# Expert rows of a mixture-of-experts block: combined by accumulating scatter DMAs instead of store, gather and add

## Chip, cores and metric

One core of one Trainium2 chip runs the whole block in one launch. The metric is the device time of one launch in microseconds. TensorE (PE) multiplies matrices, VectorE (DVE) and ScalarE (ACT) work on rows, GpSimd (POOL) does small work and issues the indirect DMAs, SyncE (SP) issues most of the plain ones.

## What is computed

A transformer block on 512 tokens of width 1024 (fp32): modulation from a conditioning vector, four parallel mixers (short convolution, pooling, neighbourhood attention, Fourier), a projection and a residual. Then a routed feed-forward with 16 experts of hidden width 512, two experts per token, both from one group of four, and a final norm. What the change touches is the last part:

```python
h2 = rms_norm(x, norm2_g) * (1 + sc2) + sh2
# gates[token, expert]: the two chosen sigmoid scores, divided by their sum; 0 elsewhere
for e in range(N_EXPERTS):
    he = silu(h @ w1[e]) * (h @ w3[e])
    y = y + gates[:, e:e + 1] * (he @ w2[e])
x = x + g2 * y
return rms_norm(x, final_g)
```

## The kernel before

Every engine has its own instruction list, written by hand; order between engines is by semaphores (`wait_ge`, `then_inc`). Precision near fp32 is reached by splitting each operand into a high part (cast to fp32r) and a low part (the rest) and making three matmuls of it.

**Up to about 230 us** the first half of the block runs: the modulation's weights stream in, then projections and mixers. The residual rows x1 (512 x 1024, four tiles of 128 tokens) stay on chip.

**Routing, about 230 to 300 us.** Tile by tile the second norm gives h2, which ScalarE's queue stores to memory (store_h2, L1515), and x1, turned round, gives the router's scores. A chain of small VectorE instructions picks two experts per token (L1942 to L1986). Each pair (token, expert) gets a rank within its expert. A block is 128 slots of one expert; if an expert has more than 128 tokens, it goes on in extra blocks from number 16 on (here there are none: 32 loads of 2 MB and 32 of 1 MB are 16 blocks). One-hot matmuls on TensorE turn (expert, rank) into `idx`, the token in each slot of each block (L1142 to L1154; `index`, L1993). `overflow_blocks` (L2010) does it for the extra blocks. An empty slot has an index past the last row, which the gather leaves out. `combine_terms` (L2108) computes, per token, its two slots (`slot_idx`) and gates (`gate`), and which of them lie in the last block.

**The expert loop, about 300 to 590 us.** Per block s: GpSimd gathers the block's rows of h2 (`gather`, L760); TensorE transposes them (`rows_in`), multiplies by w1 and w3 (`hidden1`, `hidden3`, 24 matmuls each) and by w2 in two halves of 512 columns (`expert_out0`, `expert_out1`, 12 each), the w2 part of block s-1 between those of block s. ScalarE makes the high parts of all weights, VectorE the low parts. VectorE's `expert_rows` (L2073) takes the result out of PSUM, times the modulation row g2, into `ysb`, two buffers; ScalarE's queue stores a finished buffer to the scratch tensor `expert_rows` in memory (`store_rows`, L1583), 128 rows of 4 KB. SyncE issues the weights, two buffers for each of w1, w3 and w2, each load as soon as TensorE has done with the buffer: w1 of block s waits for `hidden1` of block s-2 (L581), w3 and the halves of w2 likewise.

**The tail.** The last block's rows don't go through memory: TensorE spreads them to their tokens by a one-hot matmul (`last_hot`, L1293 to L1303). All others are fetched by token: when the store of the last but one block has landed, GpSimd issues eight indirect gathers (L790), two for each tile of tokens. VectorE adds them to x1 times their gates (`add_rows`, L2147), four pairs of instructions of 1024 columns, placed between `gated(last)`, `low_hidden` (the low part of the hidden rows, which TensorE's last matmuls need), `expert_rows` and the steps of the last block (L2194 to L2216). `add_last` adds the last block's part, and `result` makes the final norm. SyncE stores the output in eight pieces.

The scratch rows of blocks that may not be used are filled with zeros early (L549, 4.6 MB).

Of the kernel before, what the change touches and what calls it, by code (L numbers as in the profile page):

```python
# [34 lines left out]
P = 128  # L35
D = 1024
N = 512
# [34 lines left out]
def build(nc, x, c, ctx, c_ctx, ada_w, ada_b, norm1_g, norm2_g, w_in, conv_w, pool_w, pool_scale,  # L72
# [3 lines left out]
    y_dram = nc.dram_tensor("expert_rows", (NB * P, D), F32, kind="Internal").ap()  # L76
# [4 lines left out]
    with stack:  # L81
# [84 lines left out]
        xgT_0 = at("xgT_0", 180 * K1, [P, KD, P])  # L166

# [25 lines left out]
        in_last = at("in_last", cursor[1] + 256, [P, NT, 2])  # L193
        gate_last = at("gate_last", cursor[1] + 288, [P, NT, 2])
# [19 lines left out]
        slot_idx = small("slot_idx", [P, NT, 2], I32)  # L214
        gate = small("gate", [P, NT, 2])
        idx = small("idx", [P, NB], I32)
        idx1 = [small(f"idx1_{b}", [P, 8], I32) for b in range(2)]
        ints = small("ints", [1, 16], I32)
# [25 lines left out]
        slot = rt("slot", [P, NT, 2])  # L244
# [4 lines left out]
        hot_blk = rt("hot_blk", [P, NT * 2, OVER])  # L249
        hot_base = rt("hot_base", [P, NT * 2, 2, NE], BF16)  # L250
        hot_more = rt("hot_more", [P, NT * 2, 2, OVER], BF16)
# [5 lines left out]
        blk_last = rt("blk_last", [P, 1])  # L257
        blk_first = rt("blk_first", [P, NT, 2])
# [38 lines left out]
        tab_zero = sem("tab_zero")  # L297
        pads_ok = sem("pads_ok")
        zero_ok = sem("zero_ok")
# [81 lines left out]
        slots_ok = sem("slots_ok")  # L381

        idx1_ok = sem("idx1_ok")
        gather_go = sem("gather_go")
# [91 lines left out]
        def _(sp):  # L476
# [64 lines left out]
            for g in range(4):  # L541
# [6 lines left out]
            sp.wait_ge(zero_ok, 1)  # L548
            sp.dma_start(y_dram[(NE - 1) * P:, :].rearrange("(p b) (q n) -> p (b q) n", p=P, n=256),  # L549
                         zero[:].unsqueeze(1).to_broadcast([P, (OVER + 1) * 4, 256])).then_inc(stored, 16)  # L550
# [6 lines left out]
            sp.wait_ge(stored, 16)  # L557
# [74 lines left out]
            sp.wait_ge(stored, 16 + 32 * NT)  # L632
# [5 lines left out]
        def _(gp):  # L638
# [13 lines left out]
            gp.memset(tabpad[:], 0.0).then_inc(tab_zero, 1)  # L652

            gp.wait_ge(tab_zero, 1)
# [59 lines left out]
            gp.memset(zero[:], 0.0).then_inc(zero_ok, 1)  # L714
# [23 lines left out]
            gp.iota(tok[:], [[0, 1]], base=0, channel_multiplier=1, allow_small_or_imprecise_dtypes=True)  # L738
            gp.iota(tok_chunk[:].rearrange("p (t k) -> p t k", k=2), [[1, NT], [0, 2]], base=-(EMPTY // P),
# [31 lines left out]
            for i in range(NT * 2):  # L771
                ins = gp.tensor_scalar(hot_slot[:, i, :], iota_slot[:], rmod[:, i // 2, i % 2:i % 2 + 1], None,
                                       ALU.is_equal)
            ins.then_inc(hot_ok, 1)
            gp.wait_ge(idx_ok, 2)
# [6 lines left out]
            gp.wait_ge(slots_ok, 1)  # L782
            gp.wait_ge(y1_ok, n_pairs * 2 - 1)
            gp.sem_inc(gather_go, 1)
            gp.iota(iota_tok[:], [[1, N]], base=0, channel_multiplier=0, allow_small_or_imprecise_dtypes=True
                    ).then_inc(iota_ok, 1)
            gp.wait_ge(ysb_free[0], n_pairs * 16 + 16)
            gp.wait_ge(ysb_free[1], n_pairs * 16)
            gp.sem_inc(gather_go, 1)
            for t in range(NT):  # L790
                for k in range(2):
                    gp.indirect_dma_start(ygat[:, t, k, :], None, y_dram,
                                          bass.IndirectOffsetOnAxis(ap=slot_idx[:, t, k:k + 1], axis=0)
                                          ).then_inc(gat_in[t], 16)
# [5 lines left out]
        def _(pe):  # L800
# [347 lines left out]
            def overflow_index():  # L1148

                pe.wait_ge(hot_ok, 3)  # L1150
                for i in range(2 * NT):
                    m = pe.matmul(bank[6][:, 0:2 * OVER], hot_slot[:, i, :],
                                  hot_more[:, i].rearrange("p a b -> p (a b)"), start=(i == 0), stop=(i == 2 * NT - 1))
# [155 lines left out]
        def _(act):  # L1309
# [116 lines left out]
            def high_wout(i):  # L1426
# [3 lines left out]
                act.wait_ge(stored, 16)  # L1430
# [87 lines left out]

            act.wait_ge(x1_ok, 1)
# [5 lines left out]
            x1T_copy(0)  # L1525
            store_h2(0)
# [5 lines left out]
            x1T_copy(1)  # L1532
            store_h2(1)
# [4 lines left out]
            x1T_copy(2)  # L1538
            store_h2(2)
# [10 lines left out]
            store_h2(3)  # L1550
            row_copy(6)
# [31 lines left out]
            def store_rows(b, s):  # L1583

                act.wait_ge(y1_copied, s + 1)
                act.dma_start(y_dram[bass.ds(s * P, P), :], ysb[b][:]).then_inc(ysb_free[b], 16)

# [11 lines left out]
            def block_(b, s, i, prev, prev_i, store):  # L1599
# [8 lines left out]
                store_rows(b, store)  # L1608
# [4 lines left out]
            for b in range(2):  # L1613
                act.sem_inc(ysb_free[b], 16)
# [16 lines left out]
            with act.Fori(1, n_pairs - 1) as i:  # L1631
                block_(0, i * 2, i, i * 2 - 1, i - 1, i * 2 - 2)
                block_(1, i * 2 + 1, i, i * 2, i, i * 2 - 1)
            last = n_pairs * 2 - 1
            final = n_pairs - 1
            block_(0, last - 1, final, last - 2, n_pairs - 2, last - 3)
# [7 lines left out]
            store_rows(1, last - 2)  # L1644
            high_w3(1, 1)
            high_w2(1, last, final, 0)
            store_rows(0, last - 1)
# [613 lines left out]
```

## Time and profile before

| | us |
|---|---|
| median of 3 runs | 609.92 (608.38 to 611.19) |
| profiled execution | 612.55 |
| its span, first to last instruction | 610.8 |
| PE busy | 546.6 (89%) |
| DVE busy | 454.0 (74%) |
| ACT busy | 319.2 (52%) |
| POOL busy | 120.7 (20%) |
| DMA traffic | 171.50 MB, mean 281 GB/s |

The span is cut by the page into 40 slices of 15.27 us; a digit is the busy share in tenths. The DMA share is that of the packets' time on the core's 16 DMA engines; as packets overlap a little, it can stand above 1. In a group's line an idle time is what the engine waited before the instruction, and the name behind the arrow what ended the wait.

### The profile page before, as it was taken

How to read it: one execution, taken by the hardware profiler on the slowest of the kernel's cores; microseconds unless marked ns; L12 is line 12 of the kernel's file. 1: busy time of each engine (PE TensorE's matmuls, PEld its weight loads, DVE VectorE, ACT ScalarE, POOL GpSimd, SP SyncE). 2: the span in 40 equal slices, each digit the busy share in tenths (PEclk: the TensorE clock that was granted, in tenths of full speed). 3: DMA queues.
4: the chain of work that ended last, by engine and by line, in shares of the span. 5: the costliest groups of instructions: out<-in, count | busy, mean ns of one | idle time of the engine just before them, and what ended most of it. 6: DMA issues, size and time to landing. Idle time of an engine off the chain costs nothing.

```text
span 610.8 us, 7418 instructions
## 1 busy us (share of the span) xinstructions
PE 546.6 (89%) x2657; PEld 409.5 (67%) x2657; DVE 454.0 (74%) x580; ACT 319.2 (52%) x392; POOL 120.7 (20%) x123
## 2 busy tenths in 40 slices
PE   2889988999999999966999999999999999999860
PEld 2446843677676788733578788888888887877640
DVE  1358695545586545349779999999999999998687
ACT  4531141345425912254357688667768766767214
POOL 5001915333310600025211111001111101100510
PEclk9799998999999999986999999999999999999985
DMA  8999997268214700167789999999999999997543
GB/s 308 389 372 318 380 329 258 86 200 302 70 69 171 243 35 39 66 246 276 241 303 392 379 392 386 393 391 393 391 391 390 387 387 389 363 390 234 182 162 137
DMA packets 88809, 171.50 MB, mean 281 GB/s; under 512 B 5513, under 2 KB 18509, under 8 KB 88785
## 3 DMA queue, kind: packets, MB, share of 16 engines
q1 hardware_dynamic: 82498, 152.81, 70.1%
q10 hardware_dynamic: 2768, 9.97, 4.0%
q0 software_dynamic: 3520, 8.42, 3.8%
q8 instruction: 14, 0.23, 0.2%
q14 instruction: 9, 0.07, 0.0%
HBM read 158.58 MB, written 16.79 MB: 287 GB/s over the span
## 4 chain that ended last, share of the span: by engine, by line
PE 67%; DMA 14%; DVE 8%; ACT 4%; SPq 3%; issue 3%; POOL 0%; DVEq 0%; ACTq 0%; POOLq 0%
DMA ada<-in_ada_w 9%; PE psum L1195 4%; PE psum L1222 4%; PE psum L1197 4%; PE psum L1196 4%; PE psum L1224 4%; PE psum L1223 4%; PE psum L1207 3%; PE psum L1206 3%; PE psum L1205 3%; PE psum L920 3%; DMA w<-in_moe_w 3%; PE psum L922 3%; PE psum L921 3%; PE psum L1057 2%
## 5 line engine op out<-in xcount | busy, mean ns | idle before, releaser
L2058 DVE TENSOR_TENSOR w_lo<-w,w_hi 128x2048 fp32r<-128x2048 f32 x32 | 73.0, 2285 | 2.6 <-ACT w_hi L1574 2.6
L2047 DVE TENSOR_TENSOR w_lo<-w,w_hi 128x1024 fp32r<-128x1024 f32 (+2 forms) x30 | 68.4, 2282 | 0.0
L1574 ACT CAST w_hi<-w 128x2048 fp32r<-128x2048 f32 x32 | 60.4, 1919 | 10.8 <-DMA w<-in_moe_w 5.4
L1565 ACT CAST w_hi<-w 128x2048 fp32r<-128x2048 f32 x30 | 57.2, 1910 | 14.4 <-PE psum L1207 12.0
L2041 DVE TENSOR_TENSOR w_lo<-w,w_hi_a 128x2048 fp32r<-128x2048 f32 (+1 forms) x30 | 51.6, 1758 | 4.7 <-ACT w_hi_a L1561 4.7
L762 POOL COPY idx<-idx 128x1 int32 x14 | 12.6, 903 | 194.7 <-PE psum L1169 184.2
L1222 PE MATMUL psum<-w_hi,heT_hi 128*128 128x512 f32 x120 | 49.7, 414 | 0.8 <-DVE w_lo L2058 0.8
L1740 DVE SCALAR_TENSOR_TENSOR rows<-ada,cc,rows 128x512 f32<-128x512 f32 x48 | 41.6, 871 | 9.1 <-DMA ada<-in_ada_w 7.6
L1224 PE MATMUL psum<-w_hi,heT_lo 128*128 128x512 f32 x120 | 47.0, 392 | 0.0
L1196 PE MATMUL psum<-w_lo,xgT_hi 128*128 128x512 f32 x120 | 46.7, 389 | 0.0
L1223 PE MATMUL psum<-w_lo,heT_hi 128*128 128x512 f32 x120 | 46.7, 389 | 0.0
L1205 PE MATMUL psum<-w_hi,xgT_hi 128*128 128x512 f32 x120 | 46.7, 389 | 0.0
L1206 PE MATMUL psum<-w_lo,xgT_hi 128*128 128x512 f32 x120 | 46.7, 389 | 0.0
L1207 PE MATMUL psum<-w_hi,xgT_lo 128*128 128x512 f32 x120 | 46.7, 389 | 0.0
L1561 ACT CAST w_hi_a<-w 128x1024 fp32r<-128x1024 f32 x45 | 44.2, 1048 | 0.5 <-DMA w<-in_moe_w 0.5
L1597 ACT ACTIVATE sg<-psum 128x512 f32<-128x512 f32 x16 | 9.6, 599 | 56.0 <-PE psum L1197 50.0
L920 PE MATMUL psum<-hT_hi,win_hi 128*128 128x512 f32 x80 | 33.1, 414 | 3.5 <-DVE z L1808 1.5
L1195 PE MATMUL psum<-w_hi_a,xgT_hi 128*128 128x512 f32 x90 | 36.0, 400 | 0.0
L703 POOL TENSOR_TENSOR win_lo<-win,win_hi 128x1024 fp32r<-128x1024 f32 x10 | 24.3, 2432 | 58.9 <-ACT win_hi L1359 58.9
L1197 PE MATMUL psum<-w_hi_a,xgT_lo 128*128 128x512 f32 x90 | 35.1, 390 | 0.0
L922 PE MATMUL psum<-hT_hi,win_lo 128*128 128x512 f32 x80 | 31.4, 392 | 0.0
L921 PE MATMUL psum<-hT_lo,win_hi 128*128 128x512 f32 x80 | 31.2, 390 | 0.0
(338 smaller groups left out, 1214.3 us busy)
## 6 DMA issues: line engine op xcount, KB each, us to landing
w<-in_moe_w SPq DMA_DIRECT2D x32, 2048.0 KB, 13.8
w<-in_moe_w SPq DMA_DIRECT2D x32, 1024.0 KB, 13.8
ada<-in_ada_w SPq DMA_DIRECT2D x12, 2048.0 KB, 18.1
win<-in_w_in SPq DMA_DIRECT2D x8, 1024.0 KB, 14.5
expert_rows<-ysb ACTq DMA_DIRECT2D x15, 512.0 KB, 6.3
expert_rows<-zero SPq DMA_DIRECT2D x1, 4608.0 KB, 18.4
wout<-in_w_out SPq DMA_DIRECT2D x4, 1024.0 KB, 5.0
x<-in_x SPq DMA_DIRECT2D x2, 1024.0 KB, 9.6
```

The lines of the kernel that those rows point to most:

```text
L1195: pe.matmul(bank[2][:], xgT_hi[:, k, :], w_hi, start=(k == 0), stop=False)
L1196: pe.matmul(bank[2][:], xgT_hi[:, k, :], w1_lo[b][:, k, :], start=False, stop=False)
L1197: m = pe.matmul(bank[2][:], xgT_lo[:, k, :], w_hi, start=False, stop=(k == KD - 1))
L1205: pe.matmul(bank[3][:], xgT_hi[:, k, :], w3_hi[:, k, :], start=(k == 0), stop=False)
L1206: pe.matmul(bank[3][:], xgT_hi[:, k, :], w3_lo[b][:, k, :], start=False, stop=False)
L1207: m = pe.matmul(bank[3][:], xgT_lo[:, k, :], w3_hi[:, k, :], start=False, stop=(k == KD - 1))
L1222: pe.matmul(bank[5 + half][:], heT_hi[b][:, k, :], w2_hi[:, k, hs], start=(k == 0), stop=False)
L1223: pe.matmul(bank[5 + half][:], heT_hi[b][:, k, :], w2_lo[b][:, k, hs], start=False, stop=False)
L1224: m = pe.matmul(bank[5 + half][:], heT_lo[b][:, k, :], w2_hi[:, k, hs], start=False, stop=(k == KF - 1))
L1574: act.copy(w2_hi[:, :, hs], w2_sb[b][:, :, hs]).then_inc(w2_hi_ok[half], 1)
L2047: v.tensor_tensor(w3_lo[b][:, ks, :], w3_sb[b][:, ks, :], w3_hi[:, ks, :], ALU.subtract).then_inc(w3_lo_ok, n)
L2058: v.tensor_tensor(w2_lo[b][:, :, hs], w2_sb[b][:, :, hs], w2_hi[:, :, hs], ALU.subtract).then_inc(w2_lo_ok[half], 1)
```

## The change

Each slot gets its gate. `expert_rows` multiplies a row not by g2 alone but by g2 and the slot's gate, and instead of being stored the 128 rows are added in memory, by an indirect DMA with an add, to a copy of the residual (`sum_rows`, 512 rows and 128 spare ones). Empty slots now have index 512 + p, a spare row of their own. Since an accumulating DMA must not run beside another to the same rows, each scatter waits until the one of the previous block has landed. At the end the four tiles are read back by plain loads and the last block's part (still by the one-hot matmul, its gate already in it) is added.

```diff
 # memory
-    y_dram = nc.dram_tensor("expert_rows", (NB * P, D), F32, kind="Internal").ap()
+    acc_dram = nc.dram_tensor("sum_rows", (N + P, D), F32, kind="Internal").ap()
 # SyncE
-            sp.wait_ge(zero_ok, 1)
-            sp.dma_start(y_dram[(NE - 1) * P:, :]..., zero[:]...to_broadcast([P, (OVER + 1) * 4, 256])).then_inc(stored, 16)
...
+            sp.wait_ge(ysb_free[0], n_pairs * 16 + 16)
+            for t in range(NT):
+                sp.dma_start(x1[:, t, :], acc_dram[t * P:(t + 1) * P, :]).then_inc(gat_in[t], 16)
 # GpSimd, early: zeros to the spare rows, two DMAs of 64 rows
+            for b in range(2):
+                gp.dma_start(acc_dram[N + b * P // 2:N + (b + 1) * P // 2, :]..., zero[hp, :]...).then_inc(ysb_free[b], 16)
 # GpSimd, routing: one-hots of the slot, fp32 instead of bf16 (hot_mod)
-                ins = gp.tensor_scalar(hot_slot[:, i, :], iota_slot[:], rmod[...], None, ALU.is_equal)
+                ins = gp.tensor_scalar(hot_mod[:, i, :], iota_slot[:], rmod[...], None, ALU.is_equal)
 # GpSimd, loop
+            def scatter(b, s, landed):
+                gp.wait_ge(y1_copied, s + 1)
+                gp.tensor_copy(idx2[b][:, 0:1], idx[:, bass.ds(s, 1)]).then_inc(idx2_ok, 1)
+                gp.wait_ge(idx2_ok, s + 1)
+                gp.sem_inc(gather_go, 1)
+                gp.wait_ge(ysb_free[1 - b], landed)
+                gp.sem_inc(gather_go, 1)
+                gp.indirect_dma_start(acc_dram, bass.IndirectOffsetOnAxis(ap=idx2[b][:, 0:1], axis=0), ysb[b][:], None,
+                                      bounds_check=N + P - 1, oob_is_err=True, compute_op=ALU.add).then_inc(ysb_free[b], 16)
+            def next_gate(b, s):
+                gp.tensor_copy(gs1[b][:], gslot[:, bass.ds(s, 1)]).then_inc(gs_ok, 1)
...
-            with gp.Fori(1, n_pairs) as i:
+            with gp.Fori(2, n_pairs) as i:
                 for b in range(2):
                     gather(b, i * 2 + b)
+                    scatter(b, i * 2 + b - 4, (i - 1 + b) * 16)
+                    next_gate(b, i * 2 + b - 2)
+            last = n_pairs * 2 - 1
+            scatter(0, last - 3, n_pairs * 16 - 16)
+            next_gate(0, last - 1)
+            scatter(1, last - 2, n_pairs * 16)
+            next_gate(1, last)
+            scatter(0, last - 1, n_pairs * 16)
...
-            for t in range(NT):
-                for k in range(2):
-                    gp.indirect_dma_start(ygat[:, t, k, :], None, y_dram, ...slot_idx[:, t, k:k + 1]...)
 # TensorE: overflow index and the gate of every slot in one product, 40 columns, fp32
-                    m = pe.matmul(bank[6][:, 0:2 * OVER], hot_slot[:, i, :], hot_more[:, i]..., ...)
+                    m = pe.matmul(bank[6][:, 0:2 * OVER + NB], hot_mod[:, i, :], hot_more[:, i, :], ...)
 # ScalarE
+            def store_x1(t):
+                act.dma_start(acc_dram[t * P:(t + 1) * P, :], x1[:, t, :]).then_inc(acc_in, 16)
...          (called for t = 0, 1, 2 ahead of store_h2(t), for t = 3 behind store_h2(3))
-            def store_rows(b, s): ...   (and its calls)
 # VectorE, index(): an empty slot's index is at most 512 + p (tokn)
-                link(v.tensor_tensor(idx_f[:, b0:b1], idx_f[:, b0:b1], bank[6][:, 0:w], ALU.add))
+                link(v.scalar_tensor_tensor(out=idx_f[:, b0:b1], in0=idx_f[:, b0:b1], scalar=tokn[:, 0:1],
+                                            in1=bank[6][:, 0:w], op0=ALU.min, op1=ALU.add))
 # VectorE, overflow_blocks(): gates moved here out of combine_terms(); the one-hot of the block has 24 columns
 # instead of 8, hot_more holds 8 + 8 + 24 fp32 columns instead of 8 + 8 in bf16
+                pick(wsel[:], prob[:]...)
+                link(v.tensor_tensor(den[:], wsel[:, :, 0:1], wsel[:, :, 1:2], ALU.add))
+                link(v.reciprocal(den[:], den[:]))
+                link(v.tensor_tensor(gate[:], wsel[:], wide(den[:], [P, NT, 2]), ALU.mult))
...
 # VectorE, expert_rows()
+                    v.wait_ge(gs_ok, s + 1)
-                v.tensor_tensor(ysb[b][:, cs_], bank[5 + half], rows[:, G2, cs_], ALU.mult)
+                v.scalar_tensor_tensor(out=ysb[b][:, cs_], in0=bank[5 + half], scalar=gs1[b][:, 0:1],
+                                       in1=rows[:, G2, cs_], op0=ALU.mult, op1=ALU.mult)
 # VectorE, the rest of combine_terms(), add_rows() and the three gate_last instructions go; the tail becomes
             gated(last)
             low_hidden(1, last)
             expert_rows(1, last, final, 0)
             low_last(0)
             expert_rows(1, last, None, 1)
             low_last(1)
             v.wait_ge(gain_in, 32)
+            for t in range(NT):
+                add_last(t, 0)          # waits for gat_in[t]; a plain add, 512 columns
+            for t in range(NT):
+                add_last(t, 1)
+                if t >= 2:
+                    result(t - 2)
             result(2)
             result(3)
```

## Rows read from the trace of the kernel before

**Rows 1.** The page: busy tenths of TensorE and DMA in 40 equal slices.

```profile
PE   2889988999999999966999999999999999999860
DMA  8999997268214700167789999999999999997543
```

**Rows 2.** By stage: window, us, busy per engine (x instructions), clock, DMA share, GB/s.

```profile
200.00:260.00 60.00, 59.83 (x323) 46.94 (x322) 28.95 (x42) 23.14 (x45) 10.04 (x12) 1.00 0.25 92
400.00:440.00 40.00, 39.96 (x187) 32.58 (x187) 38.43 (x27) 27.11 (x23) 3.75 (x4) 1.00 1.05 393
```

**Rows 3.** DMA queues and stores, 350 to 530 us: packets, MB, share; KB, us to landing.

```profile
q1 hardware_dynamic: 30795, 61.78, 93.3%
q10 hardware_dynamic: 1440, 5.24, 7.2%
q0 software_dynamic: 1473, 2.84, 4.2%
expert_rows<-ysb ACTq DMA_DIRECT2D x10, 512.0 KB, 6.3
```

**Rows 4.** Loads of w1 (L582) and w3 (L587): issue, then us to landing.

```profile
L582 SPq DMA_DIRECT2D w<-in_moe_w x1: 382/382/382, 332.6 to 332.6; - x1
DMA to landing us min/median/max: 9.7/9.7/9.7
...
L582 SPq DMA_DIRECT2D w<-in_moe_w x1: 2367/2367/2367, 530.3 to 530.3; - x1
DMA to landing us min/median/max: 17.7/17.7/17.7
...
L587 SPq DMA_DIRECT2D w<-in_moe_w x1: 2438/2438/2438, 535.2 to 535.2; - x1
DMA to landing us min/median/max: 18.2/18.2/18.2
```

**Rows 5.** Timeline, ScalarE: start, us, instruction, [idle before <-releaser].

```profile
553.76 1.91 ACT L1565 CAST w_hi<-w 128x2048 fp32r<-128x2048 f32 x1 [1.11 <-PE psum L1207]
```

**Rows 6.** Timeline, GpSimd in one block of the loop.

```profile
395.97 0.86 POOL L762 COPY idx<-idx 128x1 int32 x1 [15.17 <-PE psum L1169]
```

**Rows 7.** Timeline, the overflow index before the loop.

```profile
295.44 0.35 PE L1152 MATMUL psum<-hot_more,hot_slot 128*128 128x16 bf16 x8
295.64 0.60 ACT L1597 ACTIVATE sg<-psum 128x512 f32<-128x512 f32 x1 [5.92 <-PE psum L1177]
295.65 1.07 PE L1169 MATMUL psum<-ident,xg 128*128 128x128 f32 x8
295.83 0.17 DVE L1997 TENSOR_SCALAR idx_f<-psum 128x8 f32<-128x8 f32 x1 [2.64 <-PE psum L1152]
296.56 7.03 PE L1183 MATMUL psum<-w,xgT 128*128 128x512 f32 x16
```

**Rows 8.** Timeline of the tail, first part.

```profile
565.28 0.34 ACTq L1586 DMA_DIRECT2D expert_rows<-ysb  x1
...
570.67 2.94 POOL L792 DMA_INDIRECT ygat<-expert_rows,slot_idx  x1 [5.54 <-DMA expert_rows<-ysb]
...
579.54 2.61 DVE L2150 SCALAR_TENSOR_TENSOR x<-ygat,gate,x 128x1024 f32<-128x1024 f32 x2 [3.55 <-DMA ygat<-expert_rows,slot_idx]
...
582.93 1.20 PE L1285 MATMUL psum<-w_hi,heT_lo 128*128 128x512 f32 x4 [3.44 <-DVE heT_lo L2063]
...
588.50 0.69 DVE L2079 TENSOR_TENSOR ysb<-psum,rows 128x512 f32<-128x512 f32 x1 [1.00 <-PE psum L1285]
```

**Rows 9.** Timeline of the tail, last part.

```profile
593.12 4.04 DVE L2161 SCALAR_TENSOR_TENSOR x<-psum,gate_last,x 128x512 f32<-128x512 f32 x6
...
595.22 1.06 ACT L1659 ACTIVATE ygat<-x 128x1024 f32<-128x1024 f32 x1 [5.38 <-DVE x L2161]
...
597.68 0.29 ACT L1661 ACTIVATE st<-st,eps 128x1 f32<-128x1 f32 x1
...
606.91 1.41 DVE L2171 SCALAR_TENSOR_TENSOR ygat<-x,st,fing 128x512 f32<-128x512 f32 x2
```

More of the change, by code:

```diff
@@ L192, in build @@
         iota_slot = at("iota_slot", cursor[1], [P, P], BF16)
-        in_last = at("in_last", cursor[1] + 256, [P, NT, 2])
-        gate_last = at("gate_last", cursor[1] + 288, [P, NT, 2])
+        gslot = at("gslot", cursor[1] + 352, [P, NB])
+        tokn = at("tokn", cursor[1] + 256, [P, 1])
+        gs1 = [at(f"gs1_{b}", cursor[1] + 448 + 32 * b, [P, 1]) for b in range(2)]
         idx_last = at("idx_last", cursor[1] + 320, [P, 1])
@@ L217, in build @@
         idx1 = [small(f"idx1_{b}", [P, 8], I32) for b in range(2)]
+        idx2 = [small(f"idx2_{b}", [P, 8], I32) for b in range(2)]
         ints = small("ints", [1, 16], I32)
@@ L713, in _ @@
             gp.wait_ge(ada_dve, 8)
-            gp.memset(zero[:], 0.0).then_inc(zero_ok, 1)
+            link(gp.memset(zero[:], 0.0))
+            for b in range(2):
+                hp = slice(b * P // 2, (b + 1) * P // 2)
+                gp.dma_start(acc_dram[N + b * P // 2:N + (b + 1) * P // 2, :].rearrange("p (q n) -> p q n", n=256),
+                             zero[hp, :].unsqueeze(1).to_broadcast([P // 2, 4, 256])).then_inc(ysb_free[b], 16)
             gp.memset(z[:, :, 0:1], 0.0)
@@ L776, in _ @@
+            def next_gate(b, s):
+                gp.tensor_copy(gs1[b][:], gslot[:, bass.ds(s, 1)]).then_inc(gs_ok, 1)
+            gp.wait_ge(idx_ok, 3)
+            for b in range(2):
+                next_gate(b, b)
+            for b in range(2):
+                gather(b, 2 + b)
+            gp.wait_ge(acc_in, 16 * NT)
             gp.wait_ge(route_ok, 1)
             n_pairs = gp.value_load(ints[0:1, 8:9], min_val=0, max_val=OVER // 2) + NE // 2
-            with gp.Fori(1, n_pairs) as i:
+            with gp.Fori(2, n_pairs) as i:
@@ L1429, in high_wout @@
                 act.wait_ge(d_ok, 1)
-                act.wait_ge(stored, 16)
+                for b in range(2):
+                    act.wait_ge(ysb_free[b], 16)
                 act.copy(wout_hi[:, 2 * i:2 * i + 2, :].rearrange("p k n -> p (k n)"),
@@ L1525, in _ @@
             x1T_copy(0)
+            store_x1(0)
             store_h2(0)
@@ L2145, in _ @@
             block_(0, last - 1, last - 2, n_pairs - 2, last - 3)
-            def add_rows(t):
-                v.wait_ge(gat_in[t], 32)
-                for k in range(2):
-                    link(v.scalar_tensor_tensor(out=x1[:, t, :], in0=ygat[:, t, k, :], scalar=gate[:, t, k:k + 1],
-                                                in1=x1[:, t, :], op0=ALU.mult, op1=ALU.add))
             def low_last(half):
@@ L2160, in add_last @@
                 v.wait_ge(ytok_ok, NT * half + t + 1)
-                ins = v.scalar_tensor_tensor(out=x1[:, t, hs], in0=tok_bank(t, half), scalar=gate_last[:, t, 0:1],
-                                             in1=x1[:, t, hs], op0=ALU.mult, op1=ALU.add)
+                if half == 0:
+                    v.wait_ge(gat_in[t], 16)
+                ins = v.tensor_tensor(x1[:, t, hs], tok_bank(t, half), x1[:, t, hs], ALU.add)
                 if half == 1:
@@ L2187, in _ @@
             low_w2(1, last, 1)
-            link(v.tensor_tensor(gate_last[:], gate[:], in_last[:], ALU.mult))
-            link(v.tensor_tensor(gate[:], gate[:], gate_last[:], ALU.subtract))
-            link(v.tensor_tensor(gate_last[:, :, 0:1], gate_last[:, :, 0:1], gate_last[:, :, 1:2], ALU.add))
             v.wait_ge(iota_ok, 2)
@@ L2194, in _ @@
             gated(last)
-            add_rows(0)
             low_hidden(1, last)
-            add_rows(1)
             expert_rows(1, last, final, 0)
```

104 lines of the change are left out of this document (33 added, 71 removed).

## The prediction

> **What bounds the kernel now.** I read the page first: the span's forty slices [rows 1]. From slice 21 on, where the expert loop runs, TensorE and the DMA line both stand at 9. The table by stage says it more sharply [rows 2]: in 400 to 440 us TensorE is busy 39.96 of 40 us and the DMA share is 1.05. So two resources are full at once (VectorE, 38.43 of 40, isn't far), and TensorE's average of 89% over the span hides it. The reader is to see that TensorE sets the pace: one block (an expert, 72 matmuls of 512 columns) per 17.97 us (197.7 us from a w1 load of block 4 to that of block 15, eleven blocks [rows 4]).
>
> The question is how much room the DMA engines have. Shares by queue over ten blocks [rows 3]: weights (q1) 93.3%, stores of expert rows (q10) 7.2%, gathers (q0) 4.2%, together 104.7%, which is what "full" looks like here (packets overlap a little). Then I followed one load of each kind through the loop [rows 4]. A w1 load issued at 332.6 lands after 9.7 us, the one issued at 530.3 after 17.7. The lag grows by some 0.7 us a block: the DMA engines need about half a microsecond more per block than TensorE. The last w1 lands at 548.0. The last w3 lands at 535.2 + 18.2 = 553.4 [rows 4], and ScalarE starts to cast it at 553.76 [rows 5]: 0.4 us in hand. As each load is issued one block time and a little before it is used, w1 at 332.6 had some 9 us in hand. From here on each microsecond of DMA work that is added before 553 us delays the end by a microsecond, less those 0.4.
>
> The tail is a chain on VectorE and GpSimd [rows 8, 9]. The store of block 14's rows is issued at 565.28, GpSimd's gathers begin when it has landed (570.67), VectorE waits for them until 579.54 and adds a pair, and only behind it comes low_hidden, for which TensorE waits 3.44 us (to 582.93). After TensorE's last matmul come the other four add_rows pairs and the final norm.
>
> **1. Loop: store becomes accumulating scatter.** Removed per block: one store of 512 KB on ScalarE's queue, 7.2% of 180 us / 1.047 / 10 = 1.24 us of full DMA time. Added: a scatter of all 128 rows of 4 KB (rows of an expert that has fewer tokens go to spare rows, so they are moved too). The software queue moved 2.84 MB in 4.2% of 180 us, 7.22 us of full time, 2.54 us per MB [rows 3]; 0.524 MB cost 1.33 us if a row that is added cost what a row that is copied costs. But an add has to read its destination as well: two reads and a write in place of a read and a write. No row of before shows such a packet. Below, it costs 1.33 us (the add is free). Above, I take the 6.3 us from issue to landing of a store [rows 3], as if the engines did nothing else meanwhile. I take twice the copied row, 2.67 us, because it is nearest to the queue's own row with the bytes counted twice. 13 such transfers (the stores of blocks 0 to 12) stand before 553 us; the last two come in the tail. 13 x (2.67 - 1.24) = +18.6 us, less the 0.4 in hand = **+18.2** (ends +1.2 - 0.4 = +0.8 and 13 x 5.06 - 0.4 = +65).
>
> The Trainium skill ("Collectives: The Full Stack", on the bandwidth ceiling and the fold count) says that a DMA add emits two read descriptors for each write on the same ring, so that such a step ran at half the rate of a copy. No run so far shows it here; by it the term would also be two passes.
>
> What else the loop gains or loses is covered. GpSimd's new instructions (a copy of the index, a copy of the gate, 0.86 us each, one more indirect issue) fall into the 15.17 us in which it waits for the next block [rows 6]; past that they would delay gathers. ScalarE loses one issue. VectorE's product with the gate, 0.71 (1.41/2, the final norm's) against 0.69 us for 512 columns [rows 8, 9], adds almost nothing to a block in which it is free 0.8 of 18 us [rows 2]. The new waits: GpSimd waits in a scatter for the previous block's scatter, behind it stand the next gather and gate copy; VectorE waits for the gate column and for the buffer, which is written again more than a block time after it was filled. All hidden while a scatter lands within about 15 us.
>
> **2. Before the loop.** (a) TensorE's eight matmuls of the overflow index become fp32 with 40 columns; they were bf16, 0.35 us for eight, right between plain1 and the transposes [rows 7]. The eight fp32 transposes beside them take 1.07; a true fp32 matmul of this kernel is recorded as two passes (16 records for 8 in plain3, 7.03 us at 512 columns). Two passes of 1.04 = 2.1, so +1.7 us, on TensorE's path and, since loads of w3 and w2 are triggered from it, on the DMA stream too. Ends: 0 (if DMA work runs on meanwhile) and +3.5 (half a plain3). (b) The gates are computed ahead of the overflow matmul, five small operations and larger one-hots, some 2 us of VectorE; it waits 2.64 us there for TensorE [rows 7], so 0, and 2 us if that cover went. After it, five small operations fewer. (c) Four stores of x1, 2.1 MB: the DMA share in 200 to 260 us is 0.25 [rows 2], so three are free; the fourth is issued behind the last h2 store, and 0.52 MB at 393 GB/s could push first loads by 1.3 us, under a ScalarE that waits 5.92 us at 295.64 [rows 7]: 0, ends 0 and +1.3. (d) The 4.6 MB of zeros become 0.5 MB from GpSimd's queue; nothing on the chain waits for the old one and TensorE is the work that hides it: 0, ends -1 and +1 (two issues ahead of GpSimd's padding).
> Sum: **+1.7**.
>
> **3. The tail**, on the clock of before. low_hidden follows the first half's cast at once, so TensorE loses its wait of 3.44: block 15's last rows are ready at 588.50 - 3.44 = 585.1, and with the casts (2.06 us) VectorE is free at 587.1 instead of 590.5 (593.12 less a pair of add_rows, 2.61). Then eight plain adds at 0.67 (4.04/6) and four results of 1.62 (1.41 and a reciprocal), no add_rows (four pairs, two of them after 590). Tile 0 is summed at 590.5; square, table load and root take 595.22 to 597.97 [rows 9], 2.86 us with a hand-over, so result 0 runs 593.4 to 595.0, one add 595.6, results 1 to 3 to 600.5. Before it was 608.3. **-7.8**. What is late next is VectorE itself. The reload needs cover: rows of block 14 ready 565.2, the scatter of 13, eight us earlier, landed near 569, the scatter of 14 issued near 570, landed by 581 (twice the 5.4 us from the store's issue to the first gather), SP loads tile 0 in some 3 us: 584, needed at 587.1 [rows 8]. Ends: -10 (the last half's matmuls no longer held up either) and -2 (reload 6 us late).
>
> **The sum:** 18.2 + 1.7 - 7.8 = +12.1 us. The profiled execution took 612.55 (span 610.8 and 1.75 around it); the median of the runs is 609.92, 2.6 less. On the median: 622.0 us, its own range 612 to 632.
>
> **The rivals.**
> A. *The add is free.* The destination is read in memory and the engines' time is set by the side of the on-chip memory, whose bytes are the same as for a store. For: nothing in the trace shows that reads from memory, rather than the on-chip side, limit the rate, and the store, whose rows are 4 KB, is the cheapest per MB (2.36 us). Against: q10, q0 and q1 all cost 2.4 to 2.6 us per MB, into the chip or out of it [rows 3], so it looks like time of the engine. Then 13 x 0.09 - 0.4 + 1.7 - 7.8 = -5.3: **604.6, faster**. It decides below 1.74 us per scatter. The Trainium skill ("DMA: Bandwidth & Descriptors", where 436 GB/s comes from) puts the ceiling at the ports of SBUF; by that rule the second read costs nothing. The trace's 393 GB/s stays under that ceiling and doesn't settle it.
> B. *The add is dear*: packets of an engine wait for their own read before the write, three to four times a copied row. 13 x (4.0 - 1.24) = 35.9, total +29.4: 639; at four times +46: 656. For: reads and writes of one row depend on each other. Against: eight rows per engine can overlap.
> C. *Between*, 1.5 passes (2.0 us): 9.9 - 0.4 + 1.7 - 7.8 = +3.4: 613.
> D. *Scatter chain sets the tail.* The two last scatters run one after the other and then the reload; from 11 us each on it decides. At 18 us each tile 0 comes at 601 instead of 587: +14 on top, 636. For: a store takes 6.3 us under load, and an add more. Against: the weights are in by then.
> That the change doesn't do what it says (weights late anyway) would show as A.
>
> **How the numbers follow.** Forecast 40%, A 25%, B 20%, C 8%, D 7%. The range 602 to 645 holds the forecast, A, C, D and the lower half of B. 0.5% (about 3 us) is what a measurement can tell: faster is A and a little of C, 0.27; within, most of what is left near 610, 0.08; slower 0.65.
>
> **What would show it.** Right: the loop's DMA share stays at 1.05 while TensorE falls to some 90% from the fifth block or so, with ScalarE's casts waiting for w; block time 19.6 to 20 us (18.0 + 0.5 + 1.43); w1's landing lag reaches 18 us by about 410 us; no wait of TensorE for heT_lo in the tail; tail from the last w3 cast (553.76) to the end 47 to 50 us against 57. Wrong: TensorE still full until the last block and q0's share near 11% (A); q0's share over 25% (B); DVE's first add of the tail waiting for a DMA (D); the overflow matmuls under 1 us.

## The result and the profile after

| | before | after |
|---|---|---|
| median of the runs side by side, us | 610.36 (608.38 to 611.19, 4 runs) | 619.14 (618.07 to 622.39, 4 runs) |
| span of the profiled execution, us | 610.8 | 618.3 |
| DMA traffic, MB | 171.50 | 167.32 |

The change makes the kernel slower: ratio 1.0158, 95% interval 1.011 to 1.0206. Predicted were 622.0 us (range 602 to 645) and slower at 65%; against the medians the change costs 8.8 us where 12.1 were forecast. The changed kernel moves fewer bytes and is slower all the same.

The page of the changed kernel: the busy tenths of TensorE and DMA, and the first line of the chain that ended last, by engine.

```profile
PE   2789989899999999966999999998898998999991
...
DMA  8999988342124702288689999999999999999653
...
PE 51%; DMA 26%; DVE 8%; SPq 7%; ACT 5%; issue 3%; POOL 1%; DVEq 0%; POOLq 0%; ACTq 0%
```

In [rows 1] TensorE's line holds 9 from slice 21 to the tail; here 8s stand in it while DMA stays at 9. On the chain that ended last DMA has 26% now and had 14% in the page of before; of these, loads of expert weights are 14%, and were 3%.

By stage (window, us, busy per engine, clock, DMA share, GB/s), against [rows 2]:

```profile
360.00:400.00 40.00, 40.00 (x194) 32.76 (x194) 38.42 (x30) 30.58 (x27) 18.35 (x11) 1.00 1.05 365
400.00:440.00 40.00, 36.30 (x169) 29.04 (x168) 33.99 (x24) 25.80 (x22) 13.90 (x10) 1.00 1.05 369
480.00:520.00 40.00, 37.41 (x175) 30.16 (x174) 35.22 (x26) 27.35 (x24) 19.01 (x13) 1.00 1.05 367
```

The first window is still full; from 400 us on TensorE is busy 36.3 of 40 us. The clock is granted in full and the DMA share is the same 1.05, but the rate is 369 GB/s where it was 393: the same busy time moves less. The DMA queues from 350 to 530 us say why (packets, MB, share; KB, us to landing), against [rows 3]:

```profile
q1 hardware_dynamic: 28667, 57.51, 86.1%
q0 software_dynamic: 2880, 8.24, 19.1%
...
sum_rows<-ysb,idx POOLq DMA_INDIRECT x10, 9.9
```

q10 (the stores) is gone; q0 has gone from 2.84 to 8.24 MB and from 4.2% to 19.1%: 4.5 times the time for 2.9 times the bytes. The weights' queue has its share pressed from 93.3% to 86.1%. The waits of 320 to 560 us (us in all, times, longest) show who pays:

```profile
ACT w_hi L1593 <- DMA w<-in_moe_w: 18.6, 7, 3.7
...
ACT w_hi_a L1589 <- DMA w<-in_moe_w: 5.4, 5, 1.7
```

ScalarE's casts wait for weights 24.0 us in all. The loads behind it (w1, then w3: issue, us to landing), against [rows 4]:

```profile
L579 SPq DMA_DIRECT2D w<-in_moe_w x1: 593/593/593, 389.3 to 389.3; - x1
DMA to landing us min/median/max: 18.7/18.7/18.7
...
L584 SPq DMA_DIRECT2D w<-in_moe_w x1: 3127/3127/3127, 394.6 to 394.6; - x1
DMA to landing us min/median/max: 21.0/21.0/21.0
```

w1's lag has reached 18.7 us at 389 us; before, the load of 386 us landed after 11.8, and a lag of 18.7 was reached only at 512. The loads of w1 come every 17.7 us up to 389 us and every 19.65 us from there to the last at 546.5.

Three cuts through the span show where the 7.5 us are: the rank's one-hot just ahead of the routing matmuls, the last w3 cast [rows 5], the end. The one-hot starts 2.0 us later than before (279.23 against 277.19), the stretch from it to the last w3 cast takes 293.2 in place of 276.6 us (+16.6), and the rest 45.9 in place of 57.0 us (-11.1). The start of the timeline's middle stretch, against [rows 7]:

```profile
279.23 1.39 DVE L2007 TENSOR_SCALAR hot_slot<-iota_slot,rank 128x128 bf16<-128x128 bf16 x8
...
297.47 1.87 PE L1172 MATMUL psum<-hot_more,hot_mod 128*128 128x40 f32 x16
...
299.38 0.17 DVE L2015 TENSOR_SCALAR idx_f<-psum 128x8 f32<-128x8 f32 x1 [3.85 <-PE psum L1172]
```

Here 1.5 of the 16.6 us are: the fp32 matmuls of overflow and gates take 1.87 us where 0.35 stood ([rows 7]; one-hot to index 20.15 against 18.64 us). The other 15.1 us are the loop's. The tail, against [rows 8, 9]:

```profile
572.40 1.91 ACT L1593 CAST w_hi<-w 128x2048 fp32r<-128x2048 f32 x1 [1.89 <-DMA w<-in_moe_w]
...
587.69 2.31 POOL L786 DMA_INDIRECT sum_rows<-ysb,idx  x1 [1.30 <-issue]
...
594.48 1.77 SPq L626 DMA_DIRECT2D x<-sum_rows  x4
594.65 0.59 ACT L1609 CAST heT_hi<-psum 128x512 fp32r<-128x512 f32 x1 [6.28 <-PE psum L1235]
595.27 0.69 DVE L2089 TENSOR_TENSOR heT_lo<-psum,heT_hi 128x512 fp32r<-128x512 f32 x1 [1.37 <-ACT heT_hi L1609]
...
598.18 1.07 PE L1300 MATMUL psum<-w_hi,heT_hi 128*128 128x512 f32 x4
...
601.10 0.75 DVE L2106 SCALAR_TENSOR_TENSOR ysb<-psum,gs,rows 128x512 f32<-128x512 f32 x1 [0.59 <-PE psum L1305]
...
603.15 4.27 DVE L2171 TENSOR_TENSOR x<-psum,x 128x512 f32<-128x512 f32 x7
```

No heT_lo wait of 3.44 us is left, no add_rows stands in the chain, and the eight adds and four results follow TensorE's last rows (601.10) with nothing between them but the last block's own steps. Before, the slowest of TensorE's groups of four matmuls behind its wait, and the stretch with its clock (0.83), were:

```profile
585.27 1.91 PE L1282 MATMUL psum<-w_lo,heT_hi 128*128 128x512 f32 x4
...
580.00:590.00 10.00, 7.07 (x24) 5.61 (x25) 7.49 (x9) 1.24 (x2) 2.52 (x2) 0.83 0.65 252
```

### The profile page after: what moved, and what is told of

It is laid out like the page before. It is cut to its first block, busy times and chain, and to the rows that moved or that the text cites. A ratio compares the mean times of both kernels' runs of the same rounds, so it can differ in the third digit from the quotient of the medians.

```text
span 618.3 us, 7511 instructions
## 1 busy us (share of the span) xinstructions
PE 548.7 (89%) x2665; PEld 410.3 (66%) x2665; DVE 440.7 (71%) x565; ACT 318.4 (51%) x392; POOL 194.1 (31%) x164
## 2 busy tenths in 40 slices
DMA packets 84346, 167.32 MB, mean 271 GB/s; under 512 B 5529, under 2 KB 13917, under 8 KB 84321
## 3 DMA queue, kind: packets, MB, share of 16 engines
q0 software_dynamic: 4688, 12.61, 9.1%
## 4 chain that ended last, share of the span: by engine, by line
PE 51%; DMA 26%; DVE 8%; SPq 7%; ACT 5%; issue 3%; POOL 1%; DVEq 0%; POOLq 0%; ACTq 0%
DMA w<-in_moe_w 14%; DMA ada<-in_ada_w 9%; PE psum L1215 3%; PE psum L940 3%; PE psum L1217 3%; PE psum L1216 3%; PE psum L1227 3%; PE psum L1226 3%; PE psum L1225 3%; PE psum L942 2%; PE psum L941 2%; PE psum L1077 2%; PE psum L1078 2%; PE psum L1079 2%; PE psum L1242 2%
## 5 line engine op out<-in xcount | busy, mean ns | idle before, releaser
L1758 DVE SCALAR_TENSOR_TENSOR rows<-ada,cc,rows 128x512 f32<-128x512 f32 x48 | 39.8, 833 | 9.8 <-DMA ada<-in_ada_w 8.3
L765 POOL COPY idx<-idx 128x1 int32 (+1 forms) x14 | 7.8, 559 | 123.2 <-PE psum L1189 123.2
L786 POOL DMA_INDIRECT sum_rows<-ysb,idx x15 | 38.0, 2531 | 16.0 <-issue 15.1
L781 POOL COPY idx<-idx 128x1 int32 x15 | 26.4, 1759 | 27.4 <-DVE ysb L2106 27.2
## 6 DMA issues: line engine op xcount, KB each, us to landing
ada<-in_ada_w SPq DMA_DIRECT2D x12, 2048.0 KB, 18.4
x<-in_x SPq DMA_DIRECT2D x2, 1024.0 KB, 10.1
```

## The experiments

All against the kernel before on the same chip; e1 to e4, e5 to e8 and e9 with e10 ran on three different chips (before: 610.20, 611.06 and 610.37 us), so between these groups the ratios compare better than the times. "Stretch" is the time from the rank's one-hot to the last w3 cast of the profiled execution, 276.6 us before and 293.2 after; it leaves out how late routing began, which differs by up to 3.6 us between profiles whose code up to there is the same (e1 and e2).

| label | edit | median us (range) | ratio (95%) | stretch us |
|---|---|---|---|---|
| e1 | after, without the add | 604.9 (603.57 to 607.83) | 0.9922 (0.9896 to 0.9947) | 277.9 |
| e2 | after, empty slots skipped | 615.11 (611.74 to 617.2) | 1.0095 (1.0059 to 1.013) | 287.1 |
| e3 | after, padding's zeros first | 617.63 (616.28 to 621.98) | 1.014 (1.0094 to 1.0185) | 293.2 |
| e4 | before, stores twice | 623.74 (623.27 to 623.96) | 1.0223 (1.0206 to 1.024) | 290.7 |
| e5 | before, low_hidden first | 609.55 (608.72 to 610.92) | 0.9969 (0.9953 to 0.9986) | 276.0 |
| e6 | e2 with slots dealt out | 602.65 (601.1 to 603.58) | 0.9857 (0.9836 to 0.9878) | 276.0 |
| e7 | after, slots dealt out | 615.25 (613.89 to 616.97) | 1.0061 (1.0038 to 1.0084) | 289.4 |
| e8 | before, slots dealt out | 609.95 (607.35 to 611.51) | 0.9977 (0.9958 to 0.9996) | 274.9 |
| e9 | e6 with zeros first | 599.85 (599.15 to 600.45) | 0.9826 (0.9806 to 0.9847) | 276.0 |
| e10 | e9 with gates in bf16 parts | 598.39 (598.08 to 599.54) | 0.9805 (0.9785 to 0.9826) | 274.8 |

### e1: is it the add?

```diff
-                                      bounds_check=N + P - 1, oob_is_err=True, compute_op=ALU.add
+                                      bounds_check=N + P - 1, oob_is_err=True
```

> The changed kernel with the scatter of each block as a plain indirect write: the add is left out (so sums are not formed). Rows, queue, issues and waits stay. Theory T (an added row takes the DMA engines twice a copied row, and the loop's end is set by total DMA work): q0's share between 350 and 530 us falls from 19.1% to some 11.5%, and the time falls by about 15 us (13 x 1.28, less what TensorE then sets), to 603 to 606. Rival F (it is the form, not the add: software queue, 128 rows with the empty ones, one scatter waiting for another): q0's share stays near 19% and the time within 3 us of 619.

604.9 us, inside what the theory gave. The software queue of 350 to 530 us in this kernel:

```profile
q0 software_dynamic: 2905, 8.24, 11.7%
...
sum_rows<-ysb,idx POOLq DMA_INDIRECT x11, 7.9
```

Same scatter, same addresses, 8.24 MB in both, and q0 costs 11.7% in place of 19.1%. With 4.2% for the gathers [rows 3] a plain scatter takes 7.5% x 180 / 1.047 / 10 = 1.29 us of full time; with the add (and 3.9% for the nine gathers of that window) 15.2%, 2.61 us. The stretch is back at 277.9 us, 1.3 over before, which is the matmuls' 1.5. The bytes in both windows are the same, so the doubling doesn't hang on how many scatters are counted into them. So the loop's whole loss is the price of the add, and neither the indirect addressing nor GpSimd's new instructions have a part in it. That the price is a second pass fits its size; no row shows the read of the destination by itself.

### e4: would any extra transfer do the same?

```diff
+                act.dma_start(y2_dram[bass.ds(s * P, P), :], ysb[b][:]).then_inc(ysb_free[b], 16)
```

> The kernel before, each finished buffer stored twice, the second time to a scratch tensor of its own. No computation changes. T (DMA work added before 553 us comes out at the end one for one): 13 x 1.24 - 0.4 = +15.7 us, 626, TensorE idle some 6% of the loop's second half. Rival (TensorE bounds the loop, DMA has room): 610 to 612.

623.74 us, 2 below. The kernel has neither add nor scatter, and its loop goes the same way: TensorE 36.4 of 40 us in 400 to 440. That window and the stores of 350 to 530 us:

```profile
400.00:440.00 40.00, 36.42 (x171) 29.23 (x170) 34.24 (x25) 26.45 (x22) 3.91 (x4) 1.00 1.05 395
...
q10 hardware_dynamic: 2592, 9.44, 12.9%
...
expert_rows<-ysb ACTq DMA_DIRECT2D x9, 512.0 KB, 6.2
second_rows<-ysb ACTq DMA_DIRECT2D x9, 512.0 KB, 8.6
```

Eighteen stores take 12.9%, 1.23 us each. Thirteen more of them are 16.1 us of DMA time, and the stretch grew by 14.1: 2.0 us were in hand, where the prediction had 0.4. By the same count the changed kernel had 2.7: 13 x (2.61 - 1.24) = 17.8 us put in, 15.1 come out.

### e2: fewer rows

An expert has fewer than 128 tokens, so a part of each scatter are rows for spare addresses. Here the empty slot's index lies past the end, and the scatter leaves it out as the gather does.

```diff
-                                      bounds_check=N + P - 1, oob_is_err=True, compute_op=ALU.add
+                                      bounds_check=N - 1, oob_is_err=False, compute_op=ALU.add
...
-                link(v.scalar_tensor_tensor(out=idx_f[:, b0:b1], in0=idx_f[:, b0:b1], scalar=tokn[:, 0:1],
-                                            in1=bank[6][:, 0:w], op0=ALU.min, op1=ALU.add))
+                link(v.tensor_tensor(idx_f[:, b0:b1], idx_f[:, b0:b1], bank[6][:, 0:w], ALU.add))
```

> The changed kernel with the add kept, but empty slots given an index past the last row and left out by the scatter, as the gather leaves them out. About 69 of 128 rows are moved. T: a scatter costs 69/128 x 2.61 = 1.41 us instead of 2.61, q0's share about 12%, time 619 - 15 = 603 to 606, faster than the kernel before (610). Rival F' (the price is per scatter: issue, serial wait, not per row): time within 3 us of 619.

Both missed: 615.11 us lies between them. Its four runs lie far apart (611.74 to 617.2), and the profiled one is the fastest. The queues, then a late window, the single microsecond from 520 us, and a cast of ScalarE:

```profile
DMA packets 32426, 64.91 MB, mean 361 GB/s; under 512 B 2071, under 2 KB 2071, under 8 KB 32425
...
q1 hardware_dynamic: 29634, 59.45, 90.8%
q0 software_dynamic: 2791, 5.45, 12.2%
```

```profile
480.00:520.00 40.00, 37.78 (x174) 30.08 (x173) 35.41 (x25) 26.36 (x23) 12.64 (x10) 1.00 1.03 355
...
520.00:521.00 1.00, 1.00 (x6) 0.82 (x5) 0.92 (x1) 0.65 (x1) 0.00 (x0) 1.00 0.49 172
...
525.88 1.91 ACT L1593 CAST w_hi<-w 128x2048 fp32r<-128x2048 f32 x1 [1.63 <-DMA w<-in_moe_w]
```

The bytes fell as meant: q0 over the whole execution from 12.61 to 8.68 MB (960 of the 1920 scattered rows), its share here from 19.1% to 12.2%. If the work were spread evenly over the DMA engines, the loop would be covered. It wasn't: the total share fell a little (1.03), the rate stood at 361 GB/s, below that of before, and TensorE still waited for weights. The single microsecond shows it most sharply: the engines are busy half of it (0.49), while a w3 load issued at 504.2 is still on its way and ScalarE waits for it until 525.88. That is what work on some of the 16 engines looks like. Slots are filled from 0 up, and slot is partition; a new theory (called S in what follows): the skipped rows relieve the engines of the upper partitions only, those of the lower ones set the pace, and a load has landed only when its slowest part has. The Trainium skill ("DMA: Bandwidth & Descriptors", the descriptor swizzle) gives such a split for a transfer of 128 partitions: engines 0 to 7 serve partitions 0 to 63, engines 8 to 15 the others. No row here splits the time by engine, so the next three runs test S by where the rows lie.

### e6, e7, e8: slots dealt out over the partitions

One line changes which partition a slot lies in: eight slots in a row go to partitions 0, 4, ..., 28, the next eight to 64, 68, ..., 92, and so on.

```diff
-            gp.iota(iota_slot[:], [[1, P]], base=0, channel_multiplier=0, allow_small_or_imprecise_dtypes=True)
+            gp.iota(iota_slot[:], [[8, 2], [64, 2], [1, 8], [16, 4]], base=0, channel_multiplier=0, allow_small_or_imprecise_dtypes=True)
```

> The changed kernel with empty slots left out by the scatter and, new, the slots of a block dealt out over the partitions (ranks go round 16 groups of partitions, by a permuted iota_slot), so that the 69 filled rows of a mean block are not all in the lower partitions. Theory S (the scatter that left out the empty rows gained 4 us and not 15 because its rows lay on half of the DMA engines, and a load waits for its slowest engine): now 69/128 of the cost everywhere, and gathers are even too: 601 to 605, DMA rate in the loop back near 390 GB/s. Rival (an added row costs more when there are fewer of them, the engines' order has no part): 613 to 616, rate near 360 GB/s.

602.65 us: 12.5 less than e2 (14.5 by the ratios), for the same rows and bytes (q0 moves 8.68 MB in both). A late window and the queues:

```profile
480.00:520.00 40.00, 40.00 (x188) 32.41 (x186) 38.72 (x28) 29.58 (x26) 17.47 (x11) 1.00 1.05 367
```

```profile
DMA packets 33659, 67.66 MB, mean 376 GB/s; under 512 B 2091, under 2 KB 2091, under 8 KB 33658
...
q1 hardware_dynamic: 30735, 61.67, 92.4%
q0 software_dynamic: 2923, 5.98, 12.8%
```

TensorE is full again (40.00 of 40), and the DMA share is back at 1.05 with 376 GB/s; in none of the 180 single microseconds from 350 to 530 us is it below 0.87. At an even load the same work fits. The rival, a row that costs more when fewer are moved, would have left the time as it was.

> The changed kernel with the slots dealt out alone; all 128 rows are scattered. S: only the gathers become even; they cost 0.7 us a block on average and up to twice that on the lower half of the engines, so at most 0.7 us less for each of 11 blocks: 613 to 617. Rival: 619.

615.25 us, as S had it. All 128 rows are scattered here, so what was dealt out are only the gathers' rows (they leave out empty slots too), and the stretch is 3.8 us shorter than after's.

> The kernel before with the slots dealt out over the partitions. S: gathers even, so DMA work per block falls by up to 0.7 us and w1's time to landing no longer grows from 9.7 to 17.7 us through the loop; the total moves little, as TensorE bounds that loop: 608 to 610. Rival: lag as before.

The tail's gathers still count slots in order here, so they fetch other rows than the reference's. 609.95 us, little to nothing in the time, since TensorE set the pace. But the lag of the last w1 is 12.6 us, where [rows 4] has 17.7:

```profile
L582 SPq DMA_DIRECT2D w<-in_moe_w x1: 372/372/372, 528.0 to 528.0; - x1
DMA to landing us min/median/max: 12.6/12.6/12.6
```

It began at 10.1 us at 330.7 and grows by 0.2 us a block, not 0.7; the last w3 lands at 547.2, 4.1 us ahead of its cast, where [rows 4, 5] have 0.4. What the prediction read as "the DMA engines need about half a microsecond more per block than TensorE" was largely gathers that lay on a part of the engines. All three runs bear S out as far as it says that the rows' places decide; which engines serve the lower partitions is the rule of the Trainium skill cited above and not seen in a row.

### e5: the tail's wait alone

```diff
-            add_rows(0)
             low_hidden(1, last)
+            add_rows(0)
```

> The kernel before with two lines exchanged in the tail: low_hidden(1, last) ahead of add_rows(0). Nothing else. Theory L (part of the tail's gain is an order on VectorE that has nothing to do with the scatter): TensorE's wait of 3.44 us for heT_lo goes, and the whole tail moves forward by about that, as four add_rows pairs remain: 610.2 - 3.4 = 606.8. Rival (VectorE's add_rows then stand in the way elsewhere, as its work is the same): within 1 us of 610.

609.55 against 611.06 us, nearer the rival than the 606.8 of the theory; the tail (last w3 cast to end) is 55.8 us, 1.2 less than before and not 3.4. VectorE's timeline:

```profile
576.40 0.69 DVE L2063 TENSOR_TENSOR heT_lo<-psum,heT_hi 128x512 fp32r<-128x512 f32 x1 [1.36 <-ACT heT_hi L1581]
...
578.66 2.61 DVE L2150 SCALAR_TENSOR_TENSOR x<-ygat,gate,x 128x1024 f32<-128x1024 f32 x2 [1.57 <-DMA ygat<-expert_rows,slot_idx]
...
581.69 2.61 DVE L2150 SCALAR_TENSOR_TENSOR x<-ygat,gate,x 128x1024 f32<-128x1024 f32 x2 [0.43 <-DMA ygat<-expert_rows,slot_idx]
584.34 0.69 DVE L2079 TENSOR_TENSOR ysb<-psum,rows 128x512 f32<-128x512 f32 x1
```

low_hidden runs at once, and TensorE's wait of 3.44 us is gone. But the rows of the last block (584.34) now stand behind both add_rows pairs and start 1.1 us earlier than before (585.42). Most of the tail's gain thus needs the add_rows themselves to go, as they do in the change.

### e3, e9: the padding's wait

The changed kernel puts two DMA issues ahead of GpSimd's zeros for the padding. There, in ScalarE's and TensorE's timeline:

```profile
111.75 1.28 POOL L715 DMA_DIRECT2D sum_rows<-zero  x2 [0.30 <-POOL zero L712]
...
113.38 0.59 ACT L1423 COPY fT<-psum 128x512 f32<-128x512 f32 x1 [6.52 <-POOL up L720]
...
114.11 0.47 PE L940 MATMUL psum<-hT_hi,win_hi 128*128 128x512 f32 x1 [2.26 <-ACT fT L1423]
...
115.68 0.63 PE L940 MATMUL psum<-hT_hi,win_hi 128*128 128x512 f32 x1
```

ScalarE's copy waits for GpSimd's last zeros, and TensorE 2.26 us for the copy. Before, the matmuls ahead of it start 1.0 us later (109.80 against 108.79) and the copy 0.5 us earlier (112.90), and TensorE waits 0.77 us. In 113 to 118 us, around the end of the longer wait, the granted clock is 0.74 (1.00 before), a part of it at the lower level of 1.2 GHz, and six matmuls of 512 columns take 0.63 us, where those before the wait take 0.39 or 0.40. In e3 and e9 the zeros and one more low part go first.

```diff
+            gp.memset(z[:, :, 0:1], 0.0)
+            gp.memset(z[:, :, N + 1:N + 2], 0.0)
+            gp.memset(up[:, :, 0:8], 0.0)
+            gp.memset(up[:, :, N + 8:N + 16], 0.0).then_inc(pads_ok, 1)
+            low_w(2)
             link(gp.memset(zero[:], 0.0))
```

> The changed kernel with GpSimd's two DMAs of zeros moved behind the padding memsets and the next low part, so that ScalarE's copy at 113 us no longer waits for the padding. Theory P (the 2.1 us by which the changed kernel enters routing late come from that wait, and from TensorE's lower clock right behind it, 0.63 against 0.39 us a matmul from 115.7 us on): 616 to 617.5. Rival (the late start is absorbed, as the loop is bound by DMA later on): 619.

617.63 us, 0.1 above the theory's range; against 619.14 the difference is inside the spread of both, so the times by themselves say nothing. The profiles say more. TensorE waits 0.77 us at this place in e3, and the clock stays at 1.00. From the matmul behind the wait to the rank's one-hot it is 163.7 us (113.25 to 276.98), as before (163.6), and 165.1 in the changed kernel (114.11 to 279.23). The four other profiles with the long wait, of 2.22 to 2.26 us, bear it out: e1, e6 and e7, with a clock of 0.80, 0.66 and 0.78 in 113 to 118 us, take 165.1 to 165.2; e2, where the clock stayed at 1.00, takes 163.8. So the padding's wait costs 1.5 us in itself and, where the clock falls, about 1.5 more. When the matmul behind the wait starts varies by itself, by up to 2.3 us between profiles of the same code (112.70 in e2, 114.97 in e1).

> The changed kernel with empty slots skipped by the scatter, the slots of a block dealt out over all partitions, and the zeros of the padding written ahead of the loads. Against the version that skips and deals out alone (602.65 us, TensorE busy 40.00 of 40 us in every loop window): the only new thing is the wait at the first weight-transposition copy, which cost at most 2 us in the changed kernel and 0 to 2 us when the zeros went first. Theory: 600 to 603 us. Rival: the wait is hidden, and the time is that of the version without it, 602 to 604 us.

599.85 us, just under the theory's range and 2.8 less than e6 (1.9 by the ratios, whose intervals just overlap: 0.9836 to 0.9878 and 0.9806 to 0.9847). The same place in e9:

```profile
110.80 0.59 ACT L1424 COPY fT<-psum 128x512 f32<-128x512 f32 x1 [5.02 <-PE psum L943]
...
111.53 0.47 PE L941 MATMUL psum<-hT_hi,win_hi 128*128 128x512 f32 x1 [0.77 <-ACT fT L1424]
...
113.00 0.39 PE L941 MATMUL psum<-hT_hi,win_hi 128*128 128x512 f32 x1
```

The wait is 0.77 again and the matmul 0.39, and it is 163.6 us from there to the one-hot. So the long wait is gone for sure, and by the profiles listed under e3 its price is some 3 us where the clock falls; the times alone don't settle the size.

### e10: the fp32 matmuls

The gates go in as three bf16 parts, so that the matmuls are bf16 with 88 columns, and VectorE adds three columns' groups at the end. The core of the edit:

```diff
-        hot_more = at("hot_more", 198 * K1, [P, NT * 2, 2 * OVER + NB])
+        hot_more = at("hot_more", 198 * K1, [P, NT * 2, 2 * OVER + 3 * NB], BF16)
...
+                for j in range(3):
+                    c0 = 2 * OVER + j * NB
+                    ins = v.tensor_tensor(hot_more[:, :, c0:c0 + NB], hot_blk[:],
+                                          g_hi[:, j, :].unsqueeze(2).to_broadcast(fb), ALU.mult)
```

> The version before it (skip, deal out, zeros first) with the gates in three bf16 parts, so that the matmuls that carry slots, overflow and gates take bf16 operands again with more columns, in place of fp32 ones of 1.87 to 2.1 us for the block of sixteen. Theory: the fp32 cost that lies ahead of the loop (+1.5 us from the one-hot to the overflow index) goes, and VectorE's nine or so further small operations (about 2 us in all) lie under its wait of 3.85 us: 1 to 1.5 us less than the version beside it, 599 to 602 us. Rival: VectorE's operations stand on the path, and nothing is gained (0 to +1 us).

598.39 us, 1.5 less than e9 and 0.6 under the range named; the intervals of the two ratios overlap, but the stretch is 1.2 less too. In the timeline:

```profile
275.29 1.39 DVE L2010 TENSOR_SCALAR hot_slot<-iota_slot,rank 128x128 bf16<-128x128 bf16 x8
...
293.18 0.48 PE L1175 MATMUL psum<-hot_more,hot_mod 128*128 128x88 bf16 x8
...
293.69 0.17 DVE L2018 TENSOR_SCALAR idx_f<-psum 128x8 f32<-128x8 f32 x1 [0.28 <-PE psum L1175]
```

0.48 us in place of 1.88, and the index comes 18.4 us after the one-hot, where e9 has 19.7. VectorE's wait fell to 0.28: its further operations used the cover up. This is the best version, 2% under the kernel before.

## Why the prediction was nearly right

It had the sign, the mechanism and the place; three terms had the wrong size. On the profiled execution it said +18.2 +1.7 -7.8 = +12.1, and +7.5 came: 15.1 in the loop, 3.5 before it, -11.1 in the tail. The errors are -3.1, +1.8 and -3.3, so one of them hid a part of the other two.

**The price of a scatter** was right: 2.67 us taken, 2.61 found, and the same scatter without the add costs 1.29 (e1). The choice of two passes rested on the queue's own row [rows 3] with the bytes doubled. The rule of the Trainium skill ("Collectives: The Full Stack", the bandwidth ceiling and the fold count), two reads for each write and so half a copy's rate, agrees: 2.61 / 1.29 = 2.0.

**The loop's term** was too large, 18.2 against 15.1. The step that failed is the cover: "0.4 in hand", read from the last w3 load alone. e4 and the changed kernel show 2.0 and 2.7. A part may lie at the start: the first scatter is issued at 334.0, and the DMA share is still only 1.01 in 330 to 338 and 1.00 in 338 to 347 us, so it may have found room (its extra is 1.37 us, an estimate from 2.61 and 1.24); where the rest lies is open. The lesson from e8 goes further: the growing lag of [rows 4] was largely uneven load, and such a lag doesn't say how much work fits.

**Before the loop** +1.7 were foreseen. The matmuls gave +1.5 (1.87 us against the 2.1 assumed), and the one-hot came 2.0 us later. Step (d), "two issues ahead of GpSimd's padding", was taken as 0 with an end at +1; TensorE's wait there grew by 1.5 us and its clock fell with it, which cost 1.6 more (165.1 against 163.6 us from there to the one-hot). What hides it was named as TensorE's work; but TensorE waits for just this copy. The sum of 3.1 us shows as 2.0 because in this profile the matmuls ahead of the wait happened to start 1.0 us earlier.

**The tail** gave -11.1 where -7.8 was worked out. In three parts: from the last w3 cast to heT_hi's cast, 22.2 against 23.0 us, -0.7; from there to the last rows 6.45 (594.65 to 601.10) against 11.76, -5.3, where the prediction had the 3.44 of the wait; from the last rows to the end 17.2 against 22.3, -5.1, where it had 4.4. The step that was mis-sized is the second. Before, the granted clock is 0.83 in 580 to 590 us, around the wait of 3.44 us, and four matmuls take up to 1.91 us; in the changed kernel, with no such wait, they take 1.07 at a clock of 1.00. That accounts for the other 1.9 us. The prediction named it ("the last half's matmuls no longer held up either") but only as an end of the range. e5 had the wait gone and little of the gain, since it left add_rows in VectorE's way.

**What was foreseen as seen in the profile:** TensorE at some 90% from the fifth block or so: 36.3 to 37.4 of 40 us from 400 us on, yes; block time of 19.6 to 20 us: 19.65 from 389 us on, yes; lag of w1 at 18 by 410 us: 18.7 at 389, yes; no wait for heT_lo in the tail, yes; tail of 47 to 50 us: 45.9, no. q0's share of 19.1% lies between the 11% of rival A and the 25% of rival B.

**The rivals.** A (the add is free, 604.6) is the changed kernel without its add: e1 took 604.9. That the second read costs nothing, which A took from a ceiling at the ports of SBUF, is not what the runs show (619.14 us with the add, 604.9 without); with 2.61 us a scatter B (three to four passes) and C (one and a half) fell too. D (the scatter chain sets the tail): the last scatter is issued at 587.69, the reload at 594.48 and lands after 5.3 us (median of its four loads), some 3.4 us ahead of the first add at 603.15. It isn't late; no add waits for it.

## What to carry to other kernels

Before putting work on a DMA queue, sum the busy shares of all queues in the stage where it lands: at 1.05 all of what was added here, less the 2.0 to 2.7 us in hand, came out as time (14.1 of 16.1 us, 15.1 of 17.8), whoever moved the bytes. An accumulating scatter cost two passes here, so fewer bytes in the total were still more time; leave out the rows that carry nothing, and deal out those that stay over all partitions, for leaving them out at one end gained only about a quarter of what was expected (4 of 15 us). The change as it stood lost 1.6%; with these two edits it gained 1.4%, and 2% with the padding's wait and the fp32 matmuls that it had brought ahead of the loop taken out again.

## What the runs showed of the hardware

- An indirect scatter of 128 rows of 4 KB with an add takes 2.61 us of full DMA time, without it 1.29, a plain store 1.24.
- A scatter that leaves out the rows at one end of a block gains less than its bytes say: 615.11 us, where 603 to 606 were expected; once the rows were dealt out over the partitions it was 602.65. In the first case the DMA share fell to 0.49 in one microsecond while a load 16 us old was still on its way.
- Around a wait of 2.22 to 2.26 us TensorE's granted clock was 0.66 to 0.80 over 5 us in four profiles and 1.00 in a fifth; around one of 0.77 it was 1.00. In the tail it was 0.83 in 580 to 590 us, around a wait of 3.44 us, and 1.00 where that wait was gone.
